# Two late weighings of ScalarE moved behind its part of head 1's turn

**Profile.** One profiled execution on the slowest core, in us unless ns is written; L12 is line 12 of the kernel. 1 busy time (PEld: TensorE's weight loads), 2 busy tenths in 40 slices (PEclk: granted clock), 3 DMA queues, 4 the chain that ended last, 5 costly groups with the idle time before them and its releaser, 6 DMA issues.

```text
span 770.3 us, 17125 instructions; the slowest of 8 cores (757.1 to 770.3 us)
## 1 busy us (share of the span) xinstructions
PE 728.7 (95%) x5422; PEld 691.6 (90%) x5422; DVE 510.3 (66%) x1032; ACT 423.7 (55%) x908; POOL 356.1 (46%) x357
## 2 busy tenths in 40 slices
PE   3787999999999988999999999999999999999995
PEld 3787999999988878999899889999999979999994
DVE  3567986532357776546854686546777659999996
ACT  4667754443645545645666375654754545655653
POOL 1025345656043334243350463144555678877774
PEclk9669999999999999999999999999999999999998
DMA  8986446555331684433443315333357629977840
GB/s 243 287 263 202 138 153 198 180 209 171 110 110 13 82 156 99 148 79 114 140 136 85 135 60 127 118 79 118 134 179 260 200 103 301 325 268 258 260 150 28
DMA packets 37783, 123.60 MB, mean 160 GB/s; under 512 B 4476, under 2 KB 8752, under 8 KB 37696
## 3 DMA queue, kind: packets, MB, share of 16 engines
q1 hardware_dynamic: 37504, 122.40, 53.1%
q0 software_dynamic: 128, 0.08, 0.0%
q10 hardware_dynamic: 64, 0.03, 0.0%
HBM read 121.94 MB, written 0.56 MB: 159 GB/s over the span
## 4 chain that ended last, share of the span: by engine, by line
PE 68%; DMA 9%; DVE 8%; issue 6%; ACT 5%; POOL 2%; SPq 1%; ACTq 0%; DVEq 0%; POOLq 0%
PE ps L567 18%; PE ps L569 18%; PE ps L568 17%; DMA w_raw<-in_wts 6%; PE ps L742 4%; PE ps L882 4%; DMA a_bc<-a_rows 2%; ACT w_hi L937 2%; PE ps L884 1%; POOL w_lo L1824 1%; PE ps L908 1%; PE ps L753 1%; ACT ps L957 1%; PE ps L754 1%; DVE w_lo L1260 1%
## 5 line engine op out<-in xcount | busy, mean ns | idle before, releaser
L1824 POOL TENSOR_TENSOR w_lo<-w_raw,w_hi 128x256 fp32r<-128x256 f32 x252 | 221.1, 909 | 278.1 <-ACT w_hi L937 278.1
L567 PE MATMUL ps<-h_hi,w_hi 128*128 128x256 f32 (+2 forms) x640 | 199.9, 312 | 2.4 <-POOL w_lo L1824 1.8
L568 PE MATMUL ps<-h_lo,w_hi 128*128 128x256 f32 (+2 forms) x640 | 195.5, 306 | 0.0
L569 PE MATMUL ps<-h_hi,w_lo 128*128 128x256 f32 (+2 forms) x640 | 195.5, 305 | 0.0
L937 ACT CAST w_hi<-w_raw 128x1024 fp32r<-128x1024 f32 x110 | 114.4, 1046 | 32.7 <-DMA w_raw<-in_wts 21.4
L567 PEld LDWEIGHTS ps<-h_hi,w_hi 128*128 128x128 f32 x640 | 121.3, 190 | 8.9 <-issue 3.3
L568 PEld LDWEIGHTS ps<-h_lo,w_hi 128*128 128x128 f32 x640 | 121.3, 190 | 5.5
L569 PEld LDWEIGHTS ps<-h_hi,w_lo 128*128 128x128 f32 x640 | 121.2, 189 | 5.6
L1260 DVE TENSOR_TENSOR w_lo<-w_raw,w_hi 128x1024 fp32r<-128x1024 f32 x47 | 60.9, 1298 | 37.2 <-ACT w_hi L937 36.6
L944 ACT ACTIVATE w_raw<-w_raw,cs 128x128 f32<-128x128 f32 x256 | 78.4, 392 | 9.8 <-DMA w_raw<-in_wts 9.8
L1824 POOL TENSOR_TENSOR f_lo<-w_raw,f_hi 128x1024 fp32r<-128x1024 f32 x29 | 70.2, 2442 | 25.4 <-ACT f_hi L937 24.7
(11 more groups left out here) (293 smaller groups left out, 1790.8 us busy)
## 6 DMA issues: line engine op xcount, KB each, us to landing
w_raw<-in_wts SPq DMA_DIRECT2D x183, 512.0 KB, 5.1
f_raw<-in_wts SPq DMA_DIRECT2D x28, 512.0 KB, 6.2
x_in<-in_x SPq DMA_DIRECT2D x4, 512.0 KB, 8.4
x_in<-in_x SPq DMA_DIRECT2D x1, 2048.0 KB, 13.2
m_bc<-m_rows SPq DMA_DIRECT2D x16, 128.0 KB, 9.9
a_bc<-a_rows SPq DMA_DIRECT2D x16, 128.0 KB, 12.4
x_in<-in_ctx SPq DMA_DIRECT2D x1, 1024.0 KB, 7.5
x_win<-in_x SPq DMA_DIRECT2D x1, 1024.0 KB, 8.1
```

The source lines that it names most:

```text
L567: mm(dst, s_hi, m_hi, start=first, stop=False)
L568: mm(dst, s_hi, m_lo, start=False, stop=False)
L569: return mm(dst, s_lo, m_hi, start=False, stop=last)
L1824: ins = gp.tensor_tensor(slots(n)[1][:, part], gates_raw(n)[:, part], slots(n)[0][:, part].bitcast(F32), ALU.subtract)
```

**Old kernel.**

| what | value |
| --- | --- |
| median of 3 runs | 771.23 us (769.9 to 772.73) |
| profiled execution: its own time, span of its slowest core (7) | 772.19 us, 770.3 us |
| spans of cores 0 to 7 | 767.3, 760.7, 757.1, 766.1, 758.1, 767.2, 766.0, 770.3 us |
| busy on core 7: TensorE, VectorE, ScalarE, GpSimd | 728.7, 510.3, 423.7, 356.1 us |
| chain that ended last | PE 68%, DMA 9%, DVE 8%, issue 6%, ACT 5% |
| granted TensorE clock of core 7 from 262 to 285 us, 285 to 300, 300 to 312 | 1.00, 0.89, 1.00 |
| wait of TensorE's state products for `k_tok` from 262 to 312 us, core 0, 1, 3, 5, 6, 7 | 4.6, 2.5, 1.3, 2.7, 2.7, 4.4 us (none listed for 2 and 4) |

**Computes.**

```python
mod_x = (jax.nn.silu(c) @ ada_w[l] + ada_b[l]).reshape(-1, 6, D_MODEL)[:, :, None, :]
hx = _modulate(x, norm1_g[l], mod_x[:, 0], mod_x[:, 1])
px = hx @ w_in[l]                                  # q, k, v, gates, o and the other branches
...
h_lat, h_ctx = _mlstm_bidirectional(ctx_parts, lat_parts, not last)   # per head: state, outputs
...
x = x + mod_x[:, 2] * y_x
hx = _modulate(x, norm2_g[l], mod_x[:, 3], mod_x[:, 4])
x = x + mod_x[:, 5] * _conv_ffn(hx, w_up[l], ff_conv_w[l], ff_conv_b[l], w_down[l], rows)
```

**Patch.** ScalarE weighed tile 6 behind head 1's o and tile 7 behind part 0 of head 2's k. It now weighs both behind part 1 of head 2's k, and there behind the steps of that part, of which the turn of head 1 is the one that ScalarE has work in. All other weighings stay, as does every other engine's program. VectorE's sums of the two tiles stood, and stand, behind its own steps of the same part.

```diff
                 for s in steps_behind(kind, g, part):
                     if s not in (("out0", 0), ("out1", 0)):
                         step(s)
-                for i in sum_at(WEIGHED_AT, kind, g, part):
-                    weigh_tile(i)
+                if (kind, g, part) == ("k", 2, 1):
+                    for i in sum_at(WEIGHED_AT, "o", 1, 0) + sum_at(WEIGHED_AT, "k", 2, 0):
+                        weigh_tile(i)
+                elif (kind, g, part) not in (("o", 1, 0), ("k", 2, 0)):
+                    for i in sum_at(WEIGHED_AT, kind, g, part):
+                        weigh_tile(i)
```

**Outcome.** About level: a run takes 0.45% less time than it did.

| | before | with the change |
| --- | --- | --- |
| median | 771.92 us | 768.58 us |
| ratio | | 0.9955, 95% interval 0.9939 to 0.9972 |
| profiled execution: its own time, span of its slowest core | 772.19 us, 770.3 us (core 7) | 768.84 us, 766.9 us (cores 0 and 5) |
| spans of cores 0 to 7 | 757.1 to 770.3 us | 766.9, 764.1, 764.5, 759.6, 761.2, 766.9, 764.4, 758.6 us |

The account below looks back on a forecast made before the run. PE was taken to set the pace, except for one hole made by ScalarE: 4.41 + 1.61 = 6.0 us, of which 5.0 was counted. 771.23 - 5.0 = 766.2 us, range 764.0 to 769.8.

Parts of the forecast that it names:

- the hole: At head 1's turn, PE waits 4.41 us for ScalarE's copies into k_tok, held up by two weighings; the change moves these behind.
- slower products: Head 1's 20 state products behind that wait take 5.71 us against 4.10 one pair of heads later; 1.61 us put down to it.
- the state copy: Behind the moved weighings (end near 291) and head 2's context copies (near 293); in time for PE at about 294, under 1 us spare.
- The forecast's own way to a loss: Paired weighings wait for their second raw tile, delaying context and state copies; PE waits some 2 us more, about 773 us; slower 0.05.
- the 6.0: Gain in us at head 1's turn on the profiled core: 4.41 of PE waiting plus 1.61 of slower state products.
- 1.0 us off the 6.0: Not every core gains 6.0 us (core 5 waits only 2.7 there; others stand 3 to 4 us below the slowest), so 5.0 taken.

**Why the prediction was right, and the step that was off.**

The forecast was 766.2 us within 764.0 to 769.8, and faster; the kernel took 768.58 us against 771.92, a ratio of 0.9955 (0.9939 to 0.9972). Direction, range and the mechanism of the hole held; the gain was put too high, 5.0 us forecast and 3.3 us measured, because one step of the forecast failed and one thing was not in it.

**The main cause.** Before, ScalarE sat idle for up to 6.8 us until a late raw tile landed, and only then did 4.9 us of weighing, which nobody needed yet, ahead of the copies of head 1's keys; TensorE waited up to 4.6 us for those copies. The change puts the copies first. It is the work and not the wait: with the change ScalarE still waits 6.59 us at that place, and with 7/8 of the two weighings left out in the old order it waits up to 7.03 us, and yet TensorE's wait for the copies is gone with the first and at most 1.03 us with the second. With one of the two weighings moved, TensorE's wait is 2.6 us at most. But the load has its part: with tile 6 loaded earlier and the old order kept, ScalarE weighs it in idle time, and TensorE waits for the copies on no core. The late load had come behind four broadcasts of rows, ahead of which it was moved in that kernel: on core 7 before, behind their issues at 263.05 to 264.37, the DMA engines are 93% busy and more from 270 to 280 us and move 37 and then 93 GB/s, against 386 GB/s from 280 to 285.

**The hole costs more than its width.** The forecast priced the hole on the slowest core at 4.41 us of waiting and 1.61 us of slower products behind it, and that was right. Head 1's 20 state products take 4.09 us now instead of 5.71, and the granted clock from 285 to 300 us is 1.00 where it was 0.89. In the old trace a single one of those products took up to 768 ns against a median of 382, which is the lower of the two clock levels (1.2 GHz against 2.4). The Trainium skill, TensorE: Matmul & The Clock Gate (Part 1: The HAM clock gate), says that an idle TensorE falls back to half rate and that activity releases it; the trace agrees, with 4.41 us of idleness ahead of the slow products.

**The step that failed: the state copy.** The forecast had the two weighings end near 291, head 2's context copies near 293, and the state copy in time for TensorE at about 294: "That fits, with under 1 us to spare." TensorE wanted it at 293.9, and it does not fit. The estimate had both exponentials follow the key copies at once. On the slowest core the second one waited 1.83 us for VectorE's mask, and on all cores the exponentials waited for masks. VectorE starts them only once TensorE has transposed head 0's output, at 281.83 on that core, and it was slowed besides: the weights of head 2's v are now split before the weighings, so that GpSimd's subtraction (283.00 to 286.23) falls on VectorE's masks, which took 1.15, 0.79 and 1.15 us where the same steps took 0.67, 0.43 and 0.67 us with GpSimd idle. The 4.77 us of weighing then ended about 292.5 us into the span, the state copy began at 294.29, and TensorE waited 0.90 us for it; seven of eight cores waited 0.6 to 1.0 us there. The eighth is the one on which GpSimd had ended early in the masks (its state copy begins 11.2 us behind head 0's transposes, against 12.1 to 12.5 on the others), so without the slower masks the step might have held; that is read from the traces and no run took it by itself. With the weighings and their sums moved behind the state copy the wait is gone on all cores: 17.0 us from head 0's transposes to head 2's late columns, where the change needs up to 18.2. The forecast's own way to a loss was a hold-up of the state copy of some 2 us because the pair of weighings waits for its second raw tile. The hold-up came, with 0.9 us, but not by that: the 16 multiplications ran in one piece of 4.77 us.

**What the forecast did not name: the loads behind the sums.** VectorE's sums of the two tiles free buffers for the next two, and later loads stand in the same queue. Comparing the slowest cores of the two profiles, TensorE came to head 2's late columns 5.06 us sooner, but the first broadcast behind the sums was issued only 1.5 us sooner (296.35 and 294.88). On the slowest core of the change ScalarE then waited 3.1 us for a later raw tile and TensorE 0.83 us for head 2's weighted values. With the 0.90 us for the state copy, and 0.8 us that no wait of 0.3 us or more accounts for, this leaves 3.45 us of the 6.0 at head 2's transposes, and from there on both take 408 us. With the weighings and sums moved one part further still, behind the state copy, TensorE's later wait grew to as much as 5.6 us, and the distance from head 0's to head 2's transposes to 80.0 us in the mean, where the change has 75.7. With 7/8 of the two weighings left out in the new order TensorE has neither wait, and the kernel takes 763.24 us, ratio 0.991 (0.9878 to 0.9941): the weighings in their new place still cost some of the time, 1.4 us in the mean by that same distance (75.7 against 74.3 us). That the queue is the link is read from the traces and not isolated. In a second profile of the change TensorE's later wait was absent, so it is not in every execution.

**The slowest core.** The forecast took 1.0 us off the 6.0 because not every core gains the same. That cores differ was right: two had no hole to lose (74.2 us from head 0's to head 2's transposes), and with the change no core is under 74.5 us and seven are at 75.3 or more. But the cores with the longest spans had the largest holes (4.41 and 4.56 us), so the slowest gained most. That the 1.0 us came near the two waits above, 1.7 us together, is luck: they were not what it was taken off for.

**What to carry to other kernels.**

Work that nobody needs yet should not stand behind a load in the program of an engine that has a hand-over to the bottleneck next: first the hand-over, then the optional work. Before moving it, follow it to both sides. What it now stands ahead of must have room for the whole block, counted with the slowest of the engines that feed it, and what its result frees (here two load buffers) must not come later for the loads behind it. It need not be the whole block: one of the two weighings moved gave as much (ratio 0.9948, 0.993 to 0.9966) as both (0.9955), for behind the rest of the hole (at most 2.6 us) the products ran at full speed (4.17 us against 5.71 to 5.85), and the state copy was in time.

**What was not expected of the hardware.**

A step of VectorE can take twice as long beside GpSimd: 0.79 and 0.96 us against 0.43 and 0.42 for the same two operations, and 1.15 us against 0.67 for three small ones, while GpSimd subtracted tiles of 128x256. The Trainium skill, GPSIMD Engine Reference (1. Specifications), names the SBUF interfaces as shared with VectorE, with contention where a VectorE instruction has two SBUF inputs or runs in a mode that uses both ports. For the two operations that read two such tiles the trace agrees, with factors of 1.8 and 2.3; the three small ones, slower by 1.7, read one tile and a column, and the trace does not show their mode.

Which core is slow changes from one execution to the next, and with a spread that is larger than the gain. In one execution of the same program the cores reached head 0's transposes between 274.70 and 281.68 us, and core 7, the slowest before with 770.3 us, was the fastest in the next profile with 758.6. Comparing a core with itself over two profiles would have told of a gain of 11.7 us that is not there; a distance between two marks in the same trace, on all cores, shows what the place gained (3.45 us on the slowest) and which waits took the rest, but not what lies ahead of the marks.
